# A decoder stack in fp32: layer norm around an early shift, another order of the projections, and extra products on TensorE

### Which function is being tuned?

```python
def hybrid_layer(x, w_in, conv_w, conv_b, dt_bias, a_log, d_skip, ssm_norm_w, sinks, w_out, ln_g, ln_b):
    proj = jnp.einsum("bld,de->ble", x, w_in)
    q, k, v, z_attn, z_ssm, xbc, dt_raw = jnp.split(proj, IN_SPLITS_2, axis=-1)
    attn = sliding_window_attention(q, k, v, sinks) * jax.nn.silu(z_attn)
    xbc = jax.nn.silu(causal_depthwise_conv(xbc, conv_w, conv_b))
    xs, bm, cm = jnp.split(xbc, [...], axis=-1)
    dt = jax.nn.softplus(dt_raw + dt_bias)
    a = -jnp.exp(a_log)
    y = ssd_chunked(xs, dt, a, bm, cm) + skip(xs, d_skip)
    ssm = gated_rmsnorm(y, z_ssm, ssm_norm_w)
    out = jnp.einsum("ble,ed->bld", jnp.concatenate([attn, ssm], axis=-1), w_out)
    return layer_norm(DEEPNORM_ALPHA * x + out, ln_g, ln_b)

def layer_norm(x, g, bias):
    mu = jnp.mean(x, axis=-1, keepdims=True)
    var = jnp.mean(jnp.square(x - mu), axis=-1, keepdims=True)
    return (x - mu) * lax.rsqrt(var + LN_EPS) * g + bias
```

### What does the change do?

It has three parts. The layer norm takes its shift from the mean of the first six `z` tiles, while the last two are still being multiplied; what is left of the mean (`rest`) is summed by small products, goes into the variance, and is subtracted as an `offset` that TensorE spreads beside the root. VectorE reads both spreads from PSUM, and ScalarE does gain and bias. In layer 1 the stores go out from another queue. The value tiles come right after the key tiles, and the decay steps, with their transposes, are done among the convolution tiles. `keep_at_work(n)` multiplies n times 256 columns into a bank that nobody reads; it is called before the memory queries' group, and before and after the spreads of `memout`, `down` and the layer norms (after it in layer 0 only).

```diff
--- before.py
+++ after.py
@@ -211,6 +211,10 @@
             e.dma_start(m.LPARS[:, :, :], m.ins["lpar"]).then_inc(*s["lpar"].add())
+    for k in range(KD):
+        e.wait_ge(*s["copied"]("ln", 1, k))
+        e.dma_start(m.out[:, k, :], m.X[:, k, :]).then_inc(*s["stored"].add(k))
+    e.wait_ge(*s["stored"](KD - 1))
...
@@ -301,6 +305,12 @@
+    def keep_at_work(n):
+        free(5)
+        for i in range(n):
+            mm(psum[5][:, 0:256], m.IDENT, m.CON[:, 0:256], True, True)
...
@@ -320,6 +330,38 @@
         emptied[6] = s["updated"]("x", key, KD - 1) if key in ("out", "memout", "down") else s["rstd"](key)
...
+    def shifted_total(L, k):
+        e.wait_ge(*s["updated"]("z", L, k))
+        first = k == KD - 2
+        if first:
+            free(6)
+        for q in range(NT):
+            w = mm(psum[6][:, q:q + 1], m.X[:, k, q * P:(q + 1) * P], m.ONEC, first and q == 0, not first)
+        if first:
+            e.wait_ge(*s["summed"](("ln", L), k))
+            free(7)
+            src = m.SUMS
+        else:
+            w.then_inc(*s["total"].add("rest", L))
+            emptied[6] = s["step"](("ln", L), "rest")
+            e.wait_ge(*s["squared"](("ln", L), k))
+            src = m.SQ[:, k % 2, :]
+        for q in range(NT):
+            w = mm(psum[7][:, q:q + 1], src[:, q * P:(q + 1) * P], m.ONEC, first and q == 0, not first)
+        if not first:
+            w.then_inc(*s["total"].add(("ln", L)))
+            emptied[7] = s["step"](("ln", L), "v")
...
+    def shifted_spread(L):
+        for b, c, made in ((6, 44, "root"), (7, 60, "offset")):
+            e.wait_ge(*s["step"](("ln", L), made))
+            free(b)
+            for q in range(NT):
+                w = mm(psum[b][:, q * P:(q + 1) * P], m.ST[:, c + q:c + q + 1].to_broadcast([P, P]), m.IDENT, q == 0, True)
+            w.then_inc(*s["spread"].add(("ln", L), b))
+            emptied[b] = s["step"]("offset", L, KD - 1)
...
@@ -459,6 +501,7 @@
+    keep_at_work(8)
...
@@ -542,7 +585,9 @@
     total("memout")
+    keep_at_work(4)
     spread("memout", 1)
+    keep_at_work(5)
...
@@ -563,27 +610,29 @@
             dense(A_hi, A_lo, KD, ("kw", L, i), "copied")
+        for i in range(2):
+            dense(A_hi, A_lo, KD, ("vw", L, i), "copied")
         for j in range(4, 12):
             dense(A_hi, A_lo, KD, ("xbc", L, j), "convolved")
-        e.wait_ge(*s["decay"](L))
...
-        for j in range(2):
-            dense(A_hi, A_lo, KD, ("vw", L, j), "copied")
...
+            if j == 4:
+                for i in range(2):
+                    e.wait_ge(*s["copied"]("vw", L, i))
+                    free(3 + i)
+                    for q in range(NT):
+                        w = turn(psum[3 + i][:, q * P:(q + 1) * P], m.vWF[:, i, q * P:(q + 1) * P])
+                    w.then_inc(*s["turned"].add("vw", L, i))
+                    emptied[3 + i] = s["moved"]("vw", L, i)
+            if j == 6:
+                e.wait_ge(*s["decay"](L))
+                free(2)
+                for c in range(NT):
+                    c16 = slice(16 * c, 16 * c + 16)
+                    w = turn(psum[2][:, c16], m.dtF[0:16, c * P:(c + 1) * P])
+                    w = turn(psum[2][:, 64 + 16 * c:80 + 16 * c], m.acF[0:16, c * P:(c + 1) * P])
+                    w = mm(psum[2][:, 128 + 16 * c:144 + 16 * c],
+                           m.acF[0:16, (c + 1) * P - 1:(c + 1) * P].to_broadcast([16, P]), m.IDENT[0:16, 0:16], True, True)
+                w.then_inc(*s["turned"].add("dt", L))
+                emptied[2] = s["moved"]("dt", L)
...
@@ -757,16 +806,28 @@
         two_tiles(range(KD, 2 * KD))
-        for j in range(2, KD):
+        for j in range(2, KD - 2):
             dense(O_hi, O_lo, 2 * KD, ("z", L, j), "updated")
-        e.wait_ge(*s["summed"]("z", L, KD - 2))
-        free(6)
-        mm(psum[6][:, :], m.CON[:, C_ONE:C_ONE + P], m.SUMS[:, :], True, False)
-        e.wait_ge(*s["updated"]("z", L, KD - 1))
-        mm(psum[6][:, :], m.CON[:, C_ONE:C_ONE + P], m.X[:, KD - 1, :], False, True).then_inc(*s["total"].add("mean", L))
-        emptied[6] = s["rstd"]("mean", L)
-        total(("ln", L))
-        spread(("ln", L), 1)
...
+        def shift():
+            e.wait_ge(*s["summed"]("z", L, KD - 3))
+            free(6)
+            mm(psum[6][:, :], m.CON[:, C_ONE:C_ONE + P], m.SUMS[:, :], True, True).then_inc(*s["total"].add("shift", L))
+            emptied[6] = s["rstd"]("shift", L)
...
+        for j, at, between in ((KD - 2, 4, shift), (KD - 1, 2 * KD - 4, lambda: shifted_total(L, KD - 2))):
+            key = ("z", L, j)
+            b = m.bank[key] = next_bank()
+            free(b)
+            product(psum[b][:, :], O_hi, O_lo, 2 * KD, key, ks=range(at), more=True)
+            between()
+            product(psum[b][:, :], O_hi, O_lo, 2 * KD, key, ks=range(at, 2 * KD))
+            emptied[b] = s["updated"](*key)
+        shifted_total(L, KD - 1)
+        keep_at_work(4)
+        shifted_spread(L)
+        if L == 0:
+            keep_at_work(5)
...
@@ -1041,35 +1102,40 @@
         feed(m.unit["dt", L] + 3)
+        def key_value(name, o, i):
+            e.wait_ge(*s["tile"](name, L, i))
+            copy(o[:, i, :], bank(name, L, i), "copied", name, L, i)
+            feed(m.unit[name, L, i] + 4)
...
             if j == 4:
-                for i in range(2):
-                    e.wait_ge(*s["tile"]("kw", L, i))
-                    copy(m.kW[:, i, :], bank("kw", L, i), "copied", "kw", L, i)
-                    feed(m.unit["kw", L, i] + 4)
+                conv_gate(3)
+                key_value("kw", m.kW, 0)
+                key_value("kw", m.kW, 1)
+                key_value("vw", m.vWF, 0)
+                key_value("vw", m.vWF, 1)
...
                 feed(m.unit["xbc", L, j] + 4)
-            conv_gate(j - 1)
-            if j == 6:
+            if j != 4:
+                conv_gate(j - 1)
+            if j == 2:
...
                     *s["exped"].add("dt", L))
-            if j == 7:
+            if j == 3:
...
                 e.activation(m.dtF[0:16, :], m.DTW[0:16, 2, :], ACT.Ln).then_inc(*s["exped"].add("log", L))
+            if j == 9:
...
-        e.wait_ge(*s["step"]("end", L))
-        e.activation(m.TM[:, 3, :], m.TM[:, 3, :], ACT.Exp).then_inc(*s["exped"].add("end", L))
-        e.activation(m.TM[:, 4, :], m.TM[:, 2, :], ACT.Exp).then_inc(*s["exped"].add("carry", L))
-        for j in range(2):
-            e.wait_ge(*s["tile"]("vw", L, j))
-            copy(m.vWF[:, j, :], bank("vw", L, j), "copied", "vw", L, j)
-            feed(m.unit["vw", L, j] + 3)
+        feed(m.unit["xbc", L, 11] + 3)
...
@@ -1165,21 +1231,24 @@
             out_hi(k)
-        feed(m.unit["z", L, KD - 1] + 3)
-        e.wait_ge(*s["total"]("mean", L))
-        copy(m.RSTD[:, 0, :], m.psum[6][:, :], "rstd", "mean", L, scale=1.0 / D)
+        last = m.unit["z", L, KD - 3]
+        feed(last + 3)
+        e.wait_ge(*s["total"]("shift", L))
+        copy(m.RSTD[:, 0, :], m.psum[6][:, :], "rstd", "shift", L, scale=1.0 / ((KD - 2) * P))
+        feed(last + 4)
         for k in range(KD):
-            e.wait_ge(*s["step"]("centred", L, k))
+            e.wait_ge(*s["updated"]("z", L, k) if k > KD - 3 else s["step"]("centred", L, k))
             square(("ln", L), k, m.X[:, k, :])
-        rstd(("ln", L), 1)
+            if k in (1, 5, 6):
+                feed(last + {1: 5, 5: 6, 6: 7}[k])
         for k in range(KD):
-            e.wait_ge(*s["updated"]("x", ("ln", L), k))
+            e.wait_ge(*s["step"]("offset", L, k))
+            e.activation(m.X[:, k, :], m.X[:, k, :], ACT.Identity, scale=m.LP[:, L_LNG + k:L_LNG + k + 1],
+                         bias=m.LP[:, L_LNB + k:L_LNB + k + 1]).then_inc(*s["copied"].add("ln", L, k))
             if L == 0:
+                e.wait_ge(*s["copied"]("ln", L, k))
...
                 feed_group(m.unit["z", 0, KD - 1] + 1, k)
-            else:
-                e.dma_start(m.out[:, k, :], m.X[:, k, :]).then_inc(*s["stored"].add(k))
-    e.wait_ge(*s["stored"](KD - 1))
...
@@ -1231,6 +1300,9 @@
+        root(key, v, r, t, u)
...
+    def root(key, v, r, t, u):
         e.tensor_scalar(r.bitcast(I32), v.bitcast(I32), -0.5, 1597463007.0, ALU.mult, ALU.add).then_inc(
...
@@ -1672,25 +1744,33 @@
         for j in range(1, 12):
+            if j == 4:
+                conv_out(3)
+                for n in (2, 3, 4):
+                    decay_steps(n)
+                feed(m.unit["vw", L, 1] + 3)
             taps(j)
-            conv_out(j - 1)
+            if j != 4:
+                conv_out(j - 1)
...
                 feed(m.unit["xbc", L, j] + 4)
-            if j >= 6:
-                decay_steps(j - 6)
+            if j in (2, 3):
+                decay_steps(j - 2)
+            if j == 6:
+                for i in range(2):
+                    e.wait_ge(*s["turned"]("vw", L, i))
+                    e.tensor_copy(m.vW[:, :, i * P:(i + 1) * P],
```

(91 more changed lines are left out.)

### What does the profiler show before the change?

How to read it: one execution, slowest core, us unless ns; L and a number is a source line. 1 busy time by engine, 2 the same in 40 slices (tenths; PEclk the granted TensorE clock), 3 DMA queues, 4 the chain that set the end, 5 groups by cost and what they waited for, 6 DMA issues and landing times.

```text
span 1766.4 us, 21272 instructions
## 1 busy us (share of the span) xinstructions
PE 1660.7 (94%) x8408; PEld 1344.1 (76%) x8408; DVE 1083.9 (61%) x1775; ACT 702.3 (40%) x1324; POOL 16.1 (1%) x24
## 2 busy tenths in 40 slices
PE   9899999999889999999999999999969899999994
PEld 7567778888678888888777788887857778888783
DVE  5689773557576555532378477756346847765734
ACT  4322442354352222322244466644124446663411
POOL 0000000000000000000000000000000000000000
PEclk9889999999999999999999999999979999999997
DMA  5311112222112222232212222222211222222211
GB/s 209 110 58 72 60 53 103 107 96 97 70 60 84 98 103 97 96 119 101 91 70 97 85 73 73 76 80 84 101 42 72 108 72 72 85 73 84 83 48 48
DMA packets 43826, 150.65 MB, mean 85 GB/s; under 512 B 4912, under 2 KB 7088, under 8 KB 43600
## 3 DMA queue, kind: packets, MB, share of 16 engines
q1 hardware_dynamic: 37584, 134.78, 20.3%
q0 software_dynamic: 2368, 8.46, 2.1%
q10 hardware_dynamic: 3776, 6.07, 1.0%
HBM read 145.55 MB, written 3.74 MB: 85 GB/s over the span
## 4 chain that ended last, share of the span: by engine, by line
PE 83%; DVE 13%; ACT 3%; issue 1%; DMA 0%; ACTq 0%; DVEq 0%
PE bank L254 23%; PE bank L257 22%; PE bank L259 22%; PE bank L298 12%; PE bank L302 3%; DVE WL L1194 2%; DVE SC L1329 2%; DVE T L1327 1%; DVE XS L1208 1%; DVE ACV L1208 1%; ACT WH L783 1%; DVE SUMS L1226 1%; DVE OL L1208 0%; DVE DTW L1648 0%; DVE G L1208 0%
## 5 line engine op out<-in xcount | busy, mean ns | idle before, releaser
L254 PE MATMUL bank<-AH,WH 128*128 128x512 f32 (+1 forms) x1368 | 552.3, 404 | 26.4 <-ACT AH L790 11.0
L257 PE MATMUL bank<-AH,WL 128*128 128x512 f32 (+1 forms) x1368 | 539.2, 394 | 0.0
L259 PE MATMUL bank<-AL,WH 128*128 128x512 f32 (+1 forms) x1368 | 514.3, 393 | 0.0
L1194 DVE TENSOR_TENSOR WL<-RAW,WH 128x1024 fp32r<-128x1024 f32 x252 | 306.7, 1220 | 186.8 <-ACT WH L783 186.8
L783 ACT ACTIVATE WH<-RAW 128x1024 fp32r<-128x1024 f32 x252 | 264.1, 1051 | 185.8 <-PE bank L254 185.6
L254 PEld LDWEIGHTS bank<-AH,WH 128*128 128x128 f32 (+1 forms) x1368 | 259.3, 190 | 92.7 <-ACT AH L790 13.9
L257 PEld LDWEIGHTS bank<-AH,WL 128*128 128x128 f32 (+1 forms) x1368 | 259.5, 190 | 56.8 <-issue 3.1
L259 PEld LDWEIGHTS bank<-AL,WH 128*128 128x128 f32 (+1 forms) x1368 | 258.3, 189 | 57.6
L254 PE MATMUL bank<-OH,WH 128*128 128x512 f32 x256 | 102.3, 400 | 8.3 <-DVE TCV L1208 3.8
L257 PE MATMUL bank<-OH,WL 128*128 128x512 f32 x256 | 100.7, 393 | 0.0
L259 PE MATMUL bank<-OL,WH 128*128 128x512 f32 x256 | 96.0, 396 | 0.0
(11 more groups left out here) (261 smaller groups left out, 2136.5 us busy)
## 6 DMA issues: line engine op xcount, KB each, us to landing
RAW<-ws_dram SPq DMA_DIRECT2D x252, 512.0 KB, 3.1
A<-decay_rows POOLq DMA_DIRECT2D x16, 512.0 KB, 5.8
out_dram<-X ACTq DMA_DIRECT2D x8, 256.0 KB, 2.1
X<-x_dram SPq DMA_DIRECT2D x7, 256.0 KB, 7.2
bias_rows<-ROW ACTq DMA_DIRECT2D x8, 192.0 KB, 1.9
STRIP<-bias_rows ACTq DMA_DIRECT2D x1, 1024.0 KB, 5.5
memX<-mem_dram ACTq DMA_DIRECT2D x1, 1024.0 KB, 6.3
CON<-con_dram SPq DMA_DIRECT2D x1, 680.0 KB, 9.7
```

Of the source, the lines that this page charges most:

```text
L254: w = e.matmul(o, wh, hi(k), start=k == 0, stop=False, skip_group_check=True)
L257: w = e.matmul(o, wl, hi(k), start=False, stop=False, skip_group_check=True)
L259: w = e.matmul(o, wh, lo(k), start=False, stop=k == nk - 1, skip_group_check=True)
L1194: e.tensor_tensor(m.WL[:, j, :], m.RAW[:, j, :], m.WH[:, j, :].bitcast(F32), ALU.subtract).then_inc(*s["unit_split"].add(u))
```

### How fast was the old version?

| what | before |
|---|---|
| time, median of 3 runs | 1766.73 us (1764.44 to 1769.45) |
| the profiled execution's own time | 1768.16 us |
| its span in the profile | 1766.4 us |
| mean granted TensorE clock | 0.967 |
| TensorE busy | 1660.7 us, 94% of the span |
| VectorE busy | 1083.9 us, 61% |
| ScalarE busy | 702.3 us, 40% |
| chain that ended last, share by engine | TensorE 83%, VectorE 13%, ScalarE 3%, issue 1% |
| DMA moved | 150.65 MB, mean 85 GB/s |

### What did the forecast say?

TensorE was taken to bound the kernel. Projections 18, layer 0's norm 14, layer 1's norm 11 and fillers 6 sum to 49 us saved, discounted to 46, giving 1720.5 us, between 1708 and 1735.

### What happened to the run time?

Run time went down by 1.5%.

| what | changed kernel |
|---|---|
| time, median of 4 runs | 1740.80 us (1739.64 to 1742.31) |
| kernel before, same chip, 4 runs | 1767.83 us (1764.44 to 1769.45) |
| ratio, 95% interval | 0.9852 (0.9840 to 0.9865) |
| span of the profiled execution | 1738.2 us (before 1766.4) |
| mean granted TensorE clock | 0.985 (before 0.967) |

The change saves 27 us where 46 were forecast. TensorE's busy time is the same though it has 122 instructions more: what went is idle time and time at half clock. A bank is one of the parts of PSUM, the memory that TensorE's products are summed in.

What follows compares the result with a forecast made beforehand.

Steps and rivals of the forecast that it cites:

- moved early, the decay steps run while TensorE has four key and value tiles to multiply, so both should go: Projections, before the decays' transposes: 5.8 us idle and about 3.5 lost to the clock vanish; 9 us per layer, 18 in all.
- a way to a slower time: Both layers: decay steps delay weight splitting and the first four banks, fillers outlast pauses, norm worth only 15 us; slower 0.02.
- 14 us in layer 0 and 11 in layer 1: Layer norms: layer 0 saves 11.5 us plus 2.5 if the clock holds; layer 1 falls from 31.4 to 20.5.
- The shift's product and the small sums inside the last two tiles: Layer norm, work added inside the tiles: costs 2 us, counted against the saving in each layer.
- The forecast's own sum for layer 0: Layer 0's norm: a 21.7 us pause becomes 8, with 2 spent inside the tiles; stated as 11.5 less.
- 6 us ahead of the hybrid layers: Full clock kept by fillers: memout and down give back 2.5 us each, the memory queries' group 1.
- 2.5 at the first layer norm: Layer 0's norm: 2.5 us more saved if the clock holds, included in its 14.

### Why was the prediction right in its direction and wrong in its size?

**The main cause of the 27 us.** The new layer norm, put into the kernel before by itself, saved 14.1 us (1766.5 to 1752.4). The projections in the new order added 4.3 us (to 1748.1, with no filler products). What is left of the 27.0 us, 8.6, is the fillers, the products of `keep_at_work`: without them the changed kernel took 1748.1 us instead of 1740.8, and the profiled spans of the two differ by 8.6. The norm takes most of the mean, the centring and the squares out of the pause behind the last product: in layer 0 that pause fell from 21.7 to 9.2 us. The forecast was 1720.5 us and at most 1735; it took 1740.8.

**The step that failed: "moved early, the decay steps run while TensorE has four key and value tiles to multiply, so both should go", 9 us in each layer.** "Both" are the 5.8 us that TensorE was idle ahead of the decays' transposes and the 3.5 us that half clock cost behind them. The old waits did go, but new ones came: the starts of the same products in the traces before and after show 2.9 us gained in each layer. The tiles of the projections have only two banks, and the copy that frees the first key tile's bank had been put on ScalarE behind the decays' logarithm, which waits for VectorE between two table loads of 1.28 us. TensorE waited 7.2 us and then worked some 4 us at half clock (its products from 926.5 to about 930.7), and in layer 1 it waited 7.2 us again. The forecast weighed the time of the decay steps against TensorE's four tiles, and had no term for when each release is due.

Behind that wait stood a second one of nearly the same length. With the key tiles copied out ahead of the logarithm and nothing else moved, the kernel took 1739.5 us: TensorE then waited 6.6 us for a weight unit that VectorE split only after 8.3 us of decay steps. With both removed, that is two weight units rounded and split ahead of those steps as well, the kernel took 1719.9 us. So the two waits, with the half clock after them, cost the change some 20 us (20.9 by the two times, 19.6 when each is taken against the kernel before in its own rounds); by the starts of the same products 9.4 us of it lie in layer 0's projections and 9.3 in layer 1's, and the rest in stretches that are the same in both kernels, where only the clock differs. The other half alone, the units split early with the key tiles still copied late, was not run.

Without the waits each layer's projections gain 12.2 to 12.3 us over the kernel before, more than the 9 of the forecast, which counted the idle time and half clock around the decays only and left out 2.2 us of waits at the value tiles. That surplus of some 6.5 us is about what the norm and the fillers fall short, so that the kernel without the two waits comes out at the forecast number of 1720.5 us in part by luck. The forecast named a way to a slower time: the lump of decay steps holds up the weight splitting and the banks, TensorE waits 15 us in each layer, and the time is about 1790 us; any slower time had 2 chances in 100. The lump did hold up a weight split, but as the second wait. The first, 7.2 us in each layer and not 15, was for a bank whose copy stood behind the logarithm on ScalarE; the logarithm started at 923.4, ahead of the lump, whose reciprocal started at 927.7. That reason the forecast did not name.

ScalarE: Activation LUTs, a page of the Trainium skill, says under "What ACT_TABLE_LOAD costs" that a load takes about 1283 ns and a drain of about 1380 ns more. The trace agrees with the load (1.28 us); here the tanh starts right at its end, at 925.38 after 924.09 + 1.28, and no drain shows. Perfetto Trace Analysis, another page of the Trainium skill, says under "Optimizing Tensor Performance" that independent groups of products should rotate through the banks so that the emptying of one overlaps the next. This kernel does rotate, through two, so a bank has to be emptied within the next tile's 5.4 us if TensorE is not to wait; in the changed kernel the copy came 12 us after its tile. In the kernel of 1719.9 us it came 4.9 us after, and TensorE did not wait.

**The layer norm: right, slightly too good.** Forecast were 14 us in layer 0 and 11 in layer 1; the traces show 12.1 and 8.9. The pause in layer 0 was 9.2 us and not 8, of which the small sums take 1.96 us at full clock. The shift's product and the small sums inside the last two tiles cost 2.75 us in each layer, and not 2 (the lead over the kernel before shrinks by 0.9 and then 1.85 us there). The forecast's own sum for layer 0, 21.7 less 8 and 2, is 11.7 and not the 11.5 that it states.

**The fillers: right that the clock holds, wrong on where it pays.** Forecast were 6 us ahead of the hybrid layers and 2.5 at the first layer norm. Ahead of the hybrid layers the traces show 2.4 us gained over the kernel before and 3.5 over the changed kernel without fillers; at the layer norms they are worth 4.4 and 1.8 us. After the norm of `down` the clock is 1.00 and was 0.50, yet that norm and the group that follows gained only 0.9 us. There the group's operand comes from VectorE and ScalarE at one tile in 2.77 us (one chain of scaling, adding, rounding and subtracting), about what TensorE needs for its 12 products of 0.227 us: it now waits 0.9 us twice. At the layer norms the fillers speed up the spreads, which everything waits for: 3.77 us in the kernel with the norm alone, 2.06 in the changed one.

### What carries over to other kernels?

When work is moved into the shadow of a busy engine, check each release on the in-order engines that it passes: here a 0.6 us copy behind a logarithm, and one weight split behind 8 us of small steps, took back some 20 us. One such wait can hide another of like length, so that taking away the first alone shows almost nothing (1.3 us by the times, nothing against the kernel before) though the pair is worth 20. Filler products pay where the products behind the pause are themselves waited for; where the next operand is late anyway, the clock they hold is spent on waiting.

### What did the runs show of the hardware beyond that?

Products with one column cost about as much of TensorE's time as their weight loads. The norm's 8 such products, 16 instructions in the trace, take 1.96 us at full clock and took 3.6 at half, though they write 8 columns in all; the first 4 of them are busy for 1.05 us, and their weight loads for 0.97. And the full clock can be held through a pause with products that do nothing: across layer 0's norm the windows read 1.00 with them, and 0.50 for 5.5 us without.
